# Low part of each weight unit: four GpSimd operations of a quarter each, in place of one

## The chip, the cores and the metric

One core of a Trainium2 chip runs the kernel in one launch. The metric is the device time in microseconds (us) from the start of the program to its end; lower is better. The program uses five engines that run side by side and meet only at semaphores: TensorE (PE, with its weight loads as PEld), VectorE (DVE), ScalarE (ACT), GpSimd (POOL) and SyncE (SP), which issues most of the transfers.

## The reference, cut to what matters

Two transformer-like blocks on 512 tokens of width 1024, all in float32. What matters here is that nearly all of the work is a matrix product of the activations with a weight matrix from memory:

```python
proj = rmsnorm(x, norm_mix) @ w_in                  # first block
y_a  = o @ w_branch_gla                             # o: gated linear attention, both directions
x    = x + merged @ w_out
gate, up = split(rmsnorm(x, norm_ffn) @ w_ffn_in)
x    = x + (silu(gate) * up) @ w_ffn_out
proj = modulated(rmsnorm(x, norm_g)) @ w_in_2       # second block
y    = sig(g_a) * (o_a @ w_branch_a) + sig(g_b) * (o_b @ w_branch_b)
x    = x + gate * (y @ w_out_2)
```

`o_a` is a dilated attention of 8 heads, `o_b` a gated recurrence of 8 heads (called HGRN below).

## The kernel before, in words

**Weights come in 112 units.** A unit is 128 partitions by 2048 float32 in most cases: 8 slices of the contraction by 256 output columns, which make two output tiles of 128x512. Sixteen units of the feed-forward's second product have 1408 columns and make one tile, two units have 1024. Three buffers hold two units each (`raw`, `whi`, `wlo`; unit u lies in slot u % 2).

**Each product is made of three.** TensorE reads operands in a format with fewer bits than float32, so weights and activations are split into a high part and a low part, and a tile is hi x hi + lo x hi + hi x lo (`pe_tile`, L428 to L430; `unit_as_ready`, L1679 to L1681; `pe_values`, L440 to L442). The split of a weight unit goes through three engines:

1. SP loads the unit into `raw` (L493, L498, L550), once the low part of the unit two before is made (`raw_free`, L419).
2. ACT copies `raw` to `whi`, which rounds it (`split_hi`, L409), once PE is done with the unit two before. ACT does this in a fixed place among its other work.
3. POOL makes `wlo = raw - whi` (`split_lo`, L413), once `s_unit_hi` says that the high part is there, and raises `s_unit_lo`.

PE waits for `s_unit_lo` ahead of the unit's first tile, so it starts no product of a unit before all of its low part is there. After the first few microseconds POOL does almost nothing else: its program is two single units, a cast of the masks (L1646) and loops over units (L1647, L1652).

**The order of the work is written by hand, engine by engine.** Each engine has a list of its own, in the order of the source, and semaphores join them. VectorE's part that the steps below touch:

- Start: for eight pieces of the decay, add (L1151), subtract (L1155) and a scan (L1160) in turn, then the lower bounds (L1165 and on). ACT waits for these before it evicts the first head's q (L685), which PE waits for at L440.
- Pooling branch: L1313 makes the low part of the attention output (two tiles from SBUF), L1310 evicts a tile of the pooled product; they alternate, and PE waits for the banks that L1310 frees (L1863).
- Branch merge: L1318 evicts, L1321 adds `gbm`, ACT rounds (L803), L1323 makes the low part. The same pattern stands at L1595, L1598, L1600 in the second block.
- Norm: L1131 scales, ACT rounds, L1126 (first) or L1123 (second) makes the low part, for which PE waits slice by slice.
- HGRN loop: a run of 28 operations on `hb` and `hw` (L1498, L1499, L1508, L1509), then L1552 and L1557 finish the head before (`ob`), and L1514 makes `hqe`. In PE's list (`hg_iteration`) two units are used for each head: tiles 0 and 1 from the first, then a wait for the second, tile 2, the scores, tile 3 and the outputs.

Of the kernel before, what the change touches and what calls it, by code (L numbers as in the profile page):

```python
# [24 lines left out]
NEG_INF = -1e30  # L25
EPS = 1e-6
LEVELS = 7
BW = 640

# [37 lines left out]
def shape_constants():  # L68
# [4 lines left out]
    masks = [(s // CHUNK == t // CHUNK) & (s <= t), (s // CHUNK == t // CHUNK) & (s > t)]  # L73
    for lev in range(LEVELS):
        half = 1 << lev
# [9 lines left out]

    dist = np.arange(BW) - (P - 1)
    n = np.maximum(dist, 0).astype(f)
# [3 lines left out]
    bucket = np.where(dist < exact, np.maximum(dist, 0), np.minimum(large, N_BUCKETS - 1))  # L91
    count = np.zeros(BW, np.int64)
    for window, dil in PATTERNS:
        count += (dist >= 0) & (dist <= window) & (dist % dil == 0)
    hot = np.zeros((N_BUCKETS + 1, BW), f)
    hot[bucket, np.arange(BW)] = count > 0
    hot[N_BUCKETS] = np.where(count > 0, np.log(np.maximum(count, 1)), NEG_INF)
# [3 lines left out]
def build(nc, inp, out):  # L101
    f32, f32r, u8 = mybir.dt.float32, mybir.dt.float32r, mybir.dt.uint8
    ALU, ACT = mybir.AluOpType, mybir.ActivationFunctionType
# [5 lines left out]
    def at(name, kb, shape, dt=f32):  # L109
        return nc.alloc_sbuf_tensor_at(name, shape, dt, offset=BASE + int(kb * KB))  # L110

    raw = at("raw", 0, [P, 2, 16 * P])
    whi = at("whi", 16, [P, 2, 16 * P], f32r)
    wlo = at("wlo", 32, [P, 2, 16 * P], f32r)
# [9 lines left out]
    vcol = at("vcol", S0 + 1, [P, P])  # L124
    masks = at("masks", S0 + 1.5, [P, LEVELS + 3, P], u8)
    mod = at("mod", S0 + 2.75, [P, 24])
# [20 lines left out]
    vrow = at("vrow", A0 + 32, [P, P])  # L147
    hot = at("hot", A0 + 34, [N_BUCKETS + 1, BW])
    brow = at("brow", A0 + 37, [A_HEADS, BW])
    mask_src = at("mask_src", A0 + 88, [P, LEVELS + 3, P])  # L150
    wup = at("wup", A0 + 40, [2 * RANK, 2, L])
# [48 lines left out]
    hk, hb = at("hk", A0 + 64, [P, L]), at("hb", A0 + 66, [P, L])  # L200
    hw = at("hw", A0 + 68, [P, LEVELS, L])
    hqe, hkd = at("hqe", A0 + 82, [P, L]), at("hkd", A0 + 84, [P, L])
# [16 lines left out]
    with ctx:  # L219
# [3 lines left out]
        def sem(name):  # L223
            return ctx.enter_context(nc.semaphore(name))
# [132 lines left out]
        s_unit_lo = sem("unit_lo")  # L357
# [52 lines left out]

        def split_lo(pool, u, slot, n=16 * P):
            pool.wait_ge(s_unit_hi, u + 1)  # L412
            nc.gpsimd.tensor_tensor(wlo[:, slot, 0:n], raw[:, slot, 0:n], whi[:, slot, 0:n].bitcast(f32),  # L413
                                    ALU.subtract).then_inc(s_unit_lo, 1)

        def unit_count(u, slot):
            return 32 * (u // 2 + 1) if isinstance(u, int) else (u - slot) * 16 + 32
# [176 lines left out]
        def _(act):  # L594
# [368 lines left out]
            def hg_factors(g):  # L963
# [8 lines left out]
                    .then_inc(s_h_ex, 1)  # L972
                for lev in range(LEVELS):
                    act.wait_ge(s_h_df, g * 8 + 2 + lev)
# [111 lines left out]
        def _(dve):  # L1086
# [389 lines left out]
            def hg_factors(g):  # L1476
# [14 lines left out]

                for lev in range(LEVELS):
                    half = 1 << lev
# [133 lines left out]
        @block.gpsimd  # L1627
        def _(pool):
            nc.gpsimd.memset(vrow[:, :], 0.0).then_inc(s_vrow_zero, 1)
            nc.gpsimd.memset(wup[:, :, :], 0.0).then_inc(s_vrow_zero, 1)  # L1630
            nc.gpsimd.memset(relb[:, :], 1.0).then_inc(s_vrow_zero, 1)

            pool.wait_ge(s_vrow_zero, 3)
            pool.dma_start(relb[0:N_BUCKETS, :], inp["rel_bias_2"]).then_inc(s_bias_src, 16)
            pool.dma_start(hot[:, :], inp["hot"]).then_inc(s_bias_src, 16)
            pool.dma_start(mask_src[:, :, :], inp["masks"]).then_inc(s_mask_src, 16)
            e = inp["edge"]
            pool.dma_start(edge[:, :, :].rearrange("p g c -> p (g c)"),
                          bass.AP(tensor=e.tensor, offset=0, ap=[[0, P], [1, NG * 2 * PAD]])).then_inc(s_edge_in, 16)
            pool.dma_start(wup[0:RANK, 0, :], inp["w_decay_up_fwd"][0]).then_inc(s_wup_in, 16)  # L1640
            pool.dma_start(wup[RANK:2 * RANK, 1, :], inp["w_decay_up_bwd"][0]).then_inc(s_wup_in, 16)
            split_lo(pool, 0, 0, KT * P)
            split_lo(pool, 1, 1)
            split_lo(pool, 2, 0)
            pool.wait_ge(s_mask_src, 16)
            nc.gpsimd.tensor_copy(masks[:, :, :], mask_src[:, :, :]).then_inc(s_masks, 1)  # L1646
            with pool.Fori(1, (U_POOL - 1) // 2) as i:  # L1647
                split_lo(pool, i * 2 + 1, 1)
                split_lo(pool, i * 2 + 2, 0)
            split_lo(pool, U_POOL, 1, 4 * 2 * P)  # L1650
            for start, end, n in ((U_BR, U_FOUT, 16 * P), (U_FOUT, U_ATT, FT // 2 * P), (U_ATT, U_END, 16 * P)):
                with pool.Fori(0, (end - start) // 2) as i:  # L1652
                    split_lo(pool, i * 2 + start, 0, n)
                    split_lo(pool, i * 2 + start + 1, 1, n)
# [478 lines left out]
```

## Time and profile before

| | |
|---|---|
| runs | 1499.00, 1503.14, 1505.86 us; median 1503.14 us |
| profiled execution: span from first to last instruction | 1499.4 us |
| PE busy | 1428.9 us, 95% of the span |
| VectorE busy | 765.6 us, 51% |
| ScalarE busy | 581.7 us, 39% |
| GpSimd busy | 509.8 us, 34% |
| GpSimd, the subtract of L413 | 503.5 us in 112 operations |
| granted TensorE clock, mean over the span | 0.978 |

### The profile page before, as it was taken

Reading aid. Unit: us, or ns where it says so; the run is one execution under the profiler, and the core shown is the slowest. Engines: PE = TensorE matmul, PEld = TensorE weight load, DVE = VectorE, ACT = ScalarE, POOL = GpSimd, SP = SyncE. Lnnn points to the kernel's source line nnn. Section 1 sums busy time; section 2 is a strip of 40 time slices with the busy share of each in tenths; the row PEclk is TensorE's granted clock in tenths of the full one; section 3 lists DMA queues with packets and bytes.
Section 4 is the critical chain, followed back from the end, with each engine's and each line's share of the span. In section 5 each row is a group of like instructions: output and inputs, shape, how many; then the busy total and the mean of one; then the engine's idle time right before and its main releaser. Section 6 shows DMA issues by size and latency. Waiting matters only on the chain.

```text
span 1499.4 us, 18963 instructions
## 1 busy us (share of the span) xinstructions
PE 1428.9 (95%) x6940; PEld 1170.4 (78%) x6940; DVE 765.6 (51%) x1262; ACT 581.7 (39%) x769; POOL 509.8 (34%) x126
## 2 busy tenths in 40 slices
PE   7899999998997999999999799989999999999997
PEld 5788888886885888888888576657888888887886
DVE  4522331455736878878511534434677777502453
ACT  6442352432244222232222444444454445433233
POOL 4232322323332434434343332205232222343341
PEclk9999999999998999999999899989999999999999
DMA  6221212212433545454333152213222211122321
GB/s 202 64 84 57 84 33 79 85 43 89 149 100 83 142 131 158 131 140 136 111 97 105 28 141 70 70 29 85 56 57 76 63 56 56 57 84 84 113 84 56
DMA packets 201601, 133.72 MB, mean 89 GB/s; under 512 B 3479, under 2 KB 197768, under 8 KB 201558
## 3 DMA queue, kind: packets, MB, share of 16 engines
q1 hardware_dynamic: 200390, 130.68, 29.8%
q10 hardware_dynamic: 848, 1.60, 0.3%
q0 software_dynamic: 320, 0.84, 0.2%
q8 instruction: 30, 0.49, 0.1%
q14 instruction: 13, 0.11, 0.0%
HBM read 130.99 MB, written 2.12 MB: 89 GB/s over the span
## 4 chain that ended last, share of the span: by engine, by line
issue 70%; POOL 14%; PE 13%; ACT 1%; DMA 1%; POOLq 0%; SPq 0%; DVE 0%; ACTq 0%
POOL wlo L413 14%; PE acc L428 3%; PE acc L430 3%; PE acc L429 3%; PE acc L1679 1%; PE acc L1681 1%; PE acc L1680 1%; DMA xnat<-in_x_dram 1%; PE mid L2024 0%; ACT hhi L645 0%; PE mid L2084 0%; POOLq L1652 0%; ACT whi L409 0%; POOL masks L1646 0%; POOLq L412 0%
## 5 line engine op out<-in xcount | busy, mean ns | idle before, releaser
L413 POOL TENSOR_TENSOR wlo<-raw,whi 128x2048 fp32r<-128x2048 f32 (+2 forms) x112 | 503.5, 4496 | 961.0 <-ACT whi L409 961.0
L428 PE MATMUL acc<-hhi,whi 128*128 128x512 f32 x1216 | 486.5, 400 | 12.0 <-POOL wlo L413 12.0
L429 PE MATMUL acc<-hlo,whi 128*128 128x512 f32 x1216 | 475.3, 391 | 0.0
L430 PE MATMUL acc<-hhi,wlo 128*128 128x512 f32 x1216 | 475.0, 391 | 0.0
L428 PEld LDWEIGHTS acc<-hhi,whi 128*128 128x128 f32 x1216 | 229.0, 188 | 71.8 <-POOL wlo L413 14.6
L430 PEld LDWEIGHTS acc<-hhi,wlo 128*128 128x128 f32 x1216 | 229.1, 188 | 48.7
L429 PEld LDWEIGHTS acc<-hlo,whi 128*128 128x128 f32 x1216 | 229.3, 189 | 48.3 <-issue 2.9
L409 ACT ACTIVATE whi<-raw 128x2048 fp32r<-128x2048 f32 (+2 forms) x112 | 205.6, 1836 | 65.2 <-PE acc L430 45.4
L1344 DVE TENSOR_TENSOR ada<-ada 128x512 f32<-128x512 f32 x24 | 108.8, 4535 | 0.8
L428 PE MATMUL acc<-ahi,whi 128*128 128x512 f32 x176 | 68.7, 390 | 0.0
L429 PE MATMUL acc<-alo,whi 128*128 128x512 f32 x176 | 68.5, 389 | 0.0
L430 PE MATMUL acc<-ahi,wlo 128*128 128x512 f32 x176 | 68.5, 389 | 0.0
L825 ACT ACTIVATE ahi<-faa 128x512 f32 (+1 forms) x22 | 13.9, 632 | 121.2 <-DVE faa L1361 121.2
L1379 DVE TENSOR_TENSOR xres<-xres,acc 128x512 f32 (+1 forms) x16 | 11.0, 687 | 79.9 <-PE acc L430 79.9
L2024 PE MATMUL mid<-hw 128*128 128x64 f32 x448 | 50.9, 274 | 0.0
L2024 PEld LDWEIGHTS mid<-hw 128*128 128x128 f32 x448 | 50.7, 192 | 0.0
L440 PE MATMUL acc<-whi,hhi 128*128 128x256 f32 x128 | 37.6, 293 | 4.8 <-ACT gq L685 4.8
L1679 PE MATMUL acc<-hhi,whi 128*128 128x512 f32 x64 | 28.2, 441 | 12.9 <-DVE hlo L1126 6.4
L430 PEld LDWEIGHTS acc<-ahi,wlo 128*128 128x128 f32 x176 | 33.0, 188 | 7.0
L429 PEld LDWEIGHTS acc<-alo,whi 128*128 128x128 f32 x176 | 33.0, 188 | 6.8
L428 PEld LDWEIGHTS acc<-ahi,whi 128*128 128x128 f32 x176 | 33.0, 188 | 6.7
L441 PE MATMUL acc<-wlo,hhi 128*128 128x256 f32 x128 | 36.8, 287 | 0.0
(338 smaller groups left out, 1987.3 us busy)
## 6 DMA issues: line engine op xcount, KB each, us to landing
raw<-in_w_in_dram SPq DMA_DIRECT2D x57, 512.0 KB
raw<-in_w_in_dram SPq DMA_DIRECT2D x26, 1024.0 KB
raw<-in_w_ffn_in_dram SPq DMA_DIRECT2D x44, 512.0 KB
ada<-in_w_ada_dram SPq DMA_DIRECT2D x24, 512.0 KB, 3.8
raw<-in_w_ffn_out_dram SPq DMA_DIRECT2D x16, 704.0 KB
raw<-in_w_out_dram SPq DMA_DIRECT2D x8, 1024.0 KB
xnat<-in_x_dram SPq DMA_DIRECT2D x8, 512.0 KB, 7.0
raw<-in_w_branch_gla_dram SPq DMA_DIRECT2D x4, 1024.0 KB
```

Source lines behind the costliest of these rows:

```text
L409: nc.scalar.activation(whi[:, slot, 0:n], raw[:, slot, 0:n], ACT.Copy).then_inc(s_unit_hi, 1)
L413: nc.gpsimd.tensor_tensor(wlo[:, slot, 0:n], raw[:, slot, 0:n], whi[:, slot, 0:n].bitcast(f32), ALU.subtract).then_inc(s_unit_lo, 1)
L428: nc.tensor.matmul(acc[bank][:, :], h, xh[:, k, :], start=(k == 0), stop=False)
L429: nc.tensor.matmul(acc[bank][:, :], h, xl[:, k, :], start=False, stop=False)
L430: last = nc.tensor.matmul(acc[bank][:, :], lo, xh[:, k, :], start=False, stop=(k == nk - 1))
L440: nc.tensor.matmul(o, xh[:, k, xs], h, start=(k == 0), stop=False)
L441: nc.tensor.matmul(o, xh[:, k, xs], lo, start=False, stop=False)
L1344: V.tensor_tensor(w[:, 0:4, :], w[:, 0:4, :], w[:, 4:8, :], ALU.add).then_inc(s_ada_step, 1)
L1679: mm(o, whi[:, slot, js], xh[:, k, :], start=(k == 0), stop=False)
L1680: mm(o, whi[:, slot, js], xl[:, k, :], start=False, stop=False)
L1681: last = mm(o, wlo[:, slot, js], xh[:, k, :], start=False, stop=(k == nk - 1))
L2024: last = mm(right_halves(M[(n + 2) % 4][:, ts], n - 1), hw[:, n - 1, ts], right_halves(hw[:, n - 1, ts], n - 1), start=True, stop=True)
```

## The change

`split_lo` issues four subtracts, each on a quarter of the unit's columns, where it issued one on all of them. Only the last raises `s_unit_lo`, by one as before, and only the first waits for the high part.

```diff
 LEVELS = 7
+LOW_PIECES = 4
 BW = 640
...
         def split_lo(pool, u, slot, n=16 * P):
             pool.wait_ge(s_unit_hi, u + 1)
-            nc.gpsimd.tensor_tensor(wlo[:, slot, 0:n], raw[:, slot, 0:n], whi[:, slot, 0:n].bitcast(f32),
-                                    ALU.subtract).then_inc(s_unit_lo, 1)
+            step = n // LOW_PIECES
+            for c in range(0, n, step):
+                last = nc.gpsimd.tensor_tensor(wlo[:, slot, c:c + step], raw[:, slot, c:c + step],
+                                               whi[:, slot, c:c + step].bitcast(f32), ALU.subtract)
+            last.then_inc(s_unit_lo, 1)
```

The lists of PE, VectorE, ScalarE and SP are the same before and after, instruction by instruction, apart from line numbers (lines behind `split_lo` stand four further down). On POOL, these are the rows of the last loop, which makes the 42 units of the second block (attention, HGRN, gates, branches and output); before:

```order
L1652 UNCONDITIONAL_BRANCH
L1652 ISA
L413 TENSOR_TENSOR wlo<-raw,whi 128x2048 [waits unit_hi]
L412 REGISTER_ALU
L413 TENSOR_TENSOR wlo<-raw,whi 128x2048 [waits unit_hi]
L1652 REGISTER_ALU
L1652 COMPARE_AND_BRANCH
L219 UNCONDITIONAL_BRANCH
```

The same place of POOL's list after the change:

```order
L1656 UNCONDITIONAL_BRANCH
L1656 ISA
L416 TENSOR_TENSOR wlo<-raw,whi 128x512 [waits unit_hi]
L416 TENSOR_TENSOR wlo<-raw,whi 128x512 x3
L413 REGISTER_ALU
L416 TENSOR_TENSOR wlo<-raw,whi 128x512 [waits unit_hi]
L416 TENSOR_TENSOR wlo<-raw,whi 128x512 x3
L1656 REGISTER_ALU
L1656 COMPARE_AND_BRANCH
L220 UNCONDITIONAL_BRANCH
```

Each operation of 2048 columns has become a first one of 512, which waits, and three that wait for nothing. At the start of POOL's list stand the second and third unit, the cast of the masks and the first loop (first block's input product); before:

```order
L413 TENSOR_TENSOR wlo<-raw,whi 128x2048 [waits unit_hi] x2
L1646 CAST masks<-mask_src 128x1280 [waits mask_src]
L1647 UNCONDITIONAL_BRANCH
L1647 ISA
L413 TENSOR_TENSOR wlo<-raw,whi 128x2048 [waits unit_hi]
L412 REGISTER_ALU
L413 TENSOR_TENSOR wlo<-raw,whi 128x2048 [waits unit_hi]
```

After the change:

```order
L416 TENSOR_TENSOR wlo<-raw,whi 128x512 [waits unit_hi]
L416 TENSOR_TENSOR wlo<-raw,whi 128x512 x3
L1650 CAST masks<-mask_src 128x1280 [waits mask_src]
L1651 UNCONDITIONAL_BRANCH
L1651 ISA
L416 TENSOR_TENSOR wlo<-raw,whi 128x512 [waits unit_hi]
L416 TENSOR_TENSOR wlo<-raw,whi 128x512 x3
L413 REGISTER_ALU
L416 TENSOR_TENSOR wlo<-raw,whi 128x512 [waits unit_hi]
L416 TENSOR_TENSOR wlo<-raw,whi 128x512 x3
```

Nothing has moved past anything else; the cast stands behind four operations where it stood behind one.

## Rows read from the trace of the kernel before

**Rows 1.** The page: busy time, share of the span and instructions of each engine

```profile
PE 1428.9 (95%) x6940; PEld 1170.4 (78%) x6940; DVE 765.6 (51%) x1262; ACT 581.7 (39%) x769; POOL 509.8 (34%) x126
```

**Rows 2.** Waits of PE: waiter, releaser, us in total, times, longest

```profile
PE acc L428 <- POOL wlo L413: 12.0, 9, 2.3
```

**Rows 3.** Groups of POOL by shape: busy us, mean ns, idle before

```profile
L413 POOL TENSOR_TENSOR wlo<-raw,whi 128x2048 fp32r<-128x2048 f32 x94 | 446.6, 4752 | 870.9 <-ACT whi L409 870.9
...
L413 POOL TENSOR_TENSOR wlo<-raw,whi 128x1024 fp32r<-128x1024 f32 x2 | 4.7, 2370 | 15.6 <-ACT whi L409 15.6
```

**Rows 4.** Timeline, 28 to 37 us, POOL and DVE: start us, duration us

```profile
29.09 4.60 POOL L413 TENSOR_TENSOR wlo<-raw,whi 128x2048 fp32r<-128x2048 f32 x1 [2.22 <-ACT whi L409]
33.63 1.71 POOL L1646 CAST masks<-mask_src 128x1280 uint8<-128x1280 f32 x1
...
32.37 1.86 DVE L1155 TENSOR_TENSOR lt<-lt 128x512 f32<-128x512 f32 x1 [0.51 <-ACT lt L672]
```

**Rows 5.** Timeline, HGRN loop, second and last head: POOL, DVE, PE

```profile
1073.43 6.22 POOL L413 TENSOR_TENSOR wlo<-raw,whi 128x2048 fp32r<-128x2048 f32 x1 [25.36 <-ACT whi L409]
...
1074.79 0.43 DVE L1509 TENSOR_TENSOR hw<-hw,hq 128x256 f32<-128x256 f32 x1
...
1076.05 4.16 DVE L1557 TENSOR_TENSOR ob<-hsq,hz 128x512 f32 x1 [0.17 <-DVE hsq L1552]
1080.13 0.68 DVE L1514 TENSOR_TENSOR hqe<-hqe,hq 128x512 f32<-128x512 f32 x1
...
1079.71 0.50 PE L428 MATMUL acc<-hhi,whi 128*128 128x512 f32 x1 [1.18 <-POOL wlo L413]
...
1280.68 6.22 POOL L413 TENSOR_TENSOR wlo<-raw,whi 128x2048 fp32r<-128x2048 f32 x1 [19.22 <-ACT whi L409]
```

**Rows 6.** PE by stretches: us, PE busy (instructions), granted clock, DMA share, GB/s

```profile
1043.60:1048.60 5.00, 5.00 (x15) 0.66 0.73 201
1079.71:1084.71 5.00, 5.00 (x22) 1.00 0.71 197
```

**Rows 7.** Timeline of PE, HGRN loop, first head

```profile
1043.60 0.50 PE L428 MATMUL acc<-hhi,whi 128*128 128x512 f32 x1 [2.25 <-POOL wlo L413]
```

**Rows 8.** Timeline, 47 to 63 us, start: POOL, DVE, PE

```profile
48.03 5.09 POOL L413 TENSOR_TENSOR wlo<-raw,whi 128x2048 fp32r<-128x2048 f32 x1 [12.69 <-ACT whi L409]
...
48.68 5.53 DVE L1160 TENSOR_TENSOR_SCAN b_all<-rst,lt 128x512 f32<-128x512 f32 x1
...
62.34 0.55 PE L440 MATMUL acc<-whi,hhi 128*128 128x256 f32 x1 [4.83 <-ACT gq L685]
```

**Rows 9.** Timeline, 355 to 362 us, pooling branch: POOL, DVE, PE

```profile
355.91 4.54 POOL L413 TENSOR_TENSOR wlo<-raw,whi 128x2048 fp32r<-128x2048 f32 x1 [9.35 <-ACT whi L409]
...
356.38 4.62 DVE L1313 TENSOR_TENSOR hlo<-o_all,hhi 128x512 fp32r<-128x512 f32 x1 [1.51 <-ACT hhi L797]
...
361.72 0.80 PE L1863 MATMUL acc<-phi,whi 128*128 128x512 f32 x1 [4.92 <-DVE gbm L1310]
```

**Rows 10.** Timeline, 469 to 476 us, first norm: DVE, PE

```profile
470.11 4.72 DVE L1126 TENSOR_TENSOR hlo<-nht,hhi 128x512 fp32r<-128x512 f32 x1 [0.25 <-ACT hhi L623]
...
474.88 0.74 PE L1679 MATMUL acc<-hhi,whi 128*128 128x512 f32 x1 [2.69 <-DVE hlo L1126]
```

**Rows 11.** Timeline, 852 to 859 us, second norm: PE

```profile
857.84 0.50 PE L1679 MATMUL acc<-hhi,whi 128*128 128x512 f32 x1 [1.47 <-DVE hlo L1123]
```

**Rows 12.** Timeline, 697 to 705 us, feed-forward: POOL, PE

```profile
697.01 4.61 POOL L413 TENSOR_TENSOR wlo<-raw,whi 128x2048 fp32r<-128x2048 f32 x1 [6.45 <-ACT whi L409]
...
704.73 0.48 PE L428 MATMUL acc<-hhi,whi 128*128 128x512 f32 x1
```

**Rows 13.** Timeline, 383 to 390 us, branch merge: POOL, DVE, PE

```profile
384.13 4.60 POOL L413 TENSOR_TENSOR wlo<-raw,whi 128x2048 fp32r<-128x2048 f32 x1 [11.10 <-ACT whi L409]
...
384.29 4.99 DVE L1321 TENSOR_TENSOR sig_ga<-sig_ga,gbm 128x512 f32<-128x512 f32 x1
...
388.81 0.47 PE L428 MATMUL acc<-hhi,whi 128*128 128x512 f32 x1
```

## The prediction

> **What bounds the kernel now.** I read the page's engine shares first, then the waits of PE, then the timelines of the places where PE waits. PE is busy for 1428.9 us of the 1499.4 [rows 1], so the time goes down only where PE idles now, and up wherever PE is made to wait longer. POOL is busy for a third. Its own work is not the limit: PE waits for L413 only nine times, 12.0 us in all [rows 2], and that is the one place where POOL stands directly on the path.
>
> What POOL does to VectorE weighs more. In [rows 4] the subtract on POOL runs from 29.09 to 33.69. L1155 on VectorE, which reads two tiles from SBUF, starts at 32.37 and ends at 34.23, which is 0.54 behind POOL's end. So a VectorE operation with two SBUF inputs that is issued during a POOL operation waits for that operation's end and then takes some 0.55. It goes the other way as well. In [rows 5] POOL is issued at 1073.43 while VectorE runs its row of L1508 and L1509; the last of these ends at 1075.22, and POOL ends at 1079.65, 4.43 later, which is about its length when nothing is in its way (4.54, [rows 9]). Seven HGRN units look like this, from 1073.43 to 1280.68, and their 6.22 is a wait of some 1.7 and then the work. One engine has the way to SBUF, the other waits for the whole operation.
>
> **What the change does, part by part.**
>
> *More operations.* 112 subtracts become 448, none wider than 512 columns. The mean is 4752 ns for 2048 columns, with such waits in it, and 2370 for 1024 [rows 3]; the clean 4540 against 2370 makes 2.12 ns a column and leaves about 0.2 us that doesn't shrink with the width. If all of that came again for each quarter, a unit would last 0.6 longer, and if POOL hides it all behind the operation before, 0. The cast in [rows 4] is issued 0.06 before the subtract ends, so part is hidden. I take 0.2 us a unit, ends 0 and 0.6. It costs time only where PE is waiting for POOL: nine units [rows 2], and a few that are just in time, for which I put 1.0 us together.
>
> *A turn for VectorE between the quarters.* This is the large effect. [rows 4] show one such boundary: POOL had the cast issued at 33.63, before the subtract's end at 33.69, and VectorE's waiting L1155 still went first (it ended at 34.23, the cast at 35.34). I take that as the rule: a waiting VectorE operation goes in at the next boundary. It then waits for a quarter (4.5 / 4 = 1.1 us) where it waited for up to 4.5. In exchange POOL's unit is later by what VectorE does in between.
>
> *What is won.* Four places where PE waits for VectorE and VectorE was held by POOL:
> - Start: the scan L1160, issued at 48.68, is held by POOL to 53.12 and ends at 54.21; PE then idles 4.83 for the head's q, which comes behind this scan and two more [rows 8]. POOL gets the way at about 48.65, when the L1155 before is done; a first quarter ends near 49.75, so this scan ends 3.3 earlier, but the next two now meet a quarter each (some 0.8 each). Won: 1.7 (ends 0 and 4.4, the whole hold).
> - Pooling branch: L1313 takes 4.62, to 0.55 behind POOL's end, then L1310 frees the bank on which PE waits 4.92 [rows 9]. Four of these pairs now share the way with four quarters, so the first comes 3.4 earlier and the sixth 2.0. PE then works in short bits, which may keep its clock low into the next unit; I put 1.0 (ends 0 and 3.4).
> - First norm: PE idles 2.69 for an L1126 that took 4.72 [rows 10]; after that VectorE's later slices meet the other quarters, but PE has these in hand. Won: 2.7 (ends 1 and 4).
> - Second norm: idle 1.47 [rows 11]. Won: 1.1 (ends 0 and 1.5).
> Small bits elsewhere, 0.5. Together 7.0, with ends of 1 and 13.
>
> The feed-forward units hold VectorE too, but PE doesn't wait there, and I cost this at nothing: the cover is POOL's end at 701.62 against PE's start at 704.73 [rows 12], 3.1 us, and what can come in between is three VectorE operations, 0.56 or less each, and the 0.2: 1.9. With that cover gone it would be the same price as in the branch merge below.
>
> *What is lost.* In the HGRN loop PE waits 1.18 for the odd unit [rows 5], so all that delays POOL there delays PE. L1557 is issued at 1076.05, during the first quarter (1075.2 to about 1076.3). Now it sits out the whole unit; with the change it goes in behind the first quarter. L1514 follows it with no break, so POOL doesn't get in between (as it didn't in the row of L1508 and L1509). Behind POOL's end at 1079.65 the pair ends at 1080.21 and 1080.81: 1.16 us that now come ahead of three quarters. With 0.2 for the operations that is 1.36 a unit, seven times: 9.5. The first HGRN unit and an attention unit, the other two of the nine, pay 0.2 each: 0.4. That L1557 ends 3 us sooner helps nobody on the path: its followers have slack, and the next odd unit again waits for the row of L1508 and L1509, whose start hangs on PE's scores.
>
> In the branch merge POOL ends at 388.73 and PE starts at 388.81 [rows 13]; L1321 and, behind ACT, L1323 (two SBUF inputs as well) would go in between: 2 x 0.56 + 0.2 - 0.08 = 1.24. The same pattern stands once more in the second block (POOL at 1414.57): 2.5 for both.
>
> So far 9.5 + 0.4 + 1.0 + 2.5 - 7.0 = +6.4 us.
>
> *The clock.* In the first HGRN head PE idled 2.25 before the unit [rows 7], and behind it the granted clock falls to 0.66 of full speed in the mean of the next 5 us, which means part at 1.2 GHz: 15 matmuls where the same stretch behind an idle of 1.18 holds 22 at 1.00 [rows 6]. Seven matmuls of 5 / 22 = 0.227 us are 1.6 us. Behind the 2.69 of [rows 10] the clock fell too, as the 0.74 of its first matmul shows beside 0.50. The new idle of the seven heads, 1.18 + 1.36 = 2.54, lies between these two. It needn't fall each time; I take four of seven, 6.4 us (ends 0 and 11.2).
>
> Sum: +12.8 us. The profiled execution has only its span of 1499.4; the runs have a median of 1503.1, 3.7 more, and I add the difference to the median: **1516 us**.
>
> **A rule that speaks the other way.** The row on the boundary in [rows 4] is a single case, and the cast there has a wait of its own in front. The Trainium skill, page "SBUF — State Buffer", section "Who interferes with whom", says that the pair of ports which VectorE shares with GpSimd is held for a whole instruction and that issue order decides who blocks. If the quarters count as issued when POOL's queue has them, all four are ahead of L1557, and the rule gives the first rival below; the one boundary in this trace agrees with the other reading.
>
> **The rivals.**
> 1. *The quarters keep the way among themselves*, as VectorE's row of L1508 and L1509 does [rows 5]. Then neither the wins nor the pair's 1.16 come about, PE's new idle is about 1.4, under the 2.25 that cost clock, and only the operations are paid: 9 x 0.2 + 1.0 = 2.8, at 0.6 each 6.4. Time 1506, not slower. For it: POOL too issues its next operation before the end of the last. Against it: [rows 4]. What decides is whether L1557 starts at the end of the first quarter or of the last. Chance 0.20.
> 2. *The pair goes in, but the clock holds* in nearly all heads: +6.4, 1509.5. The only idle known between 1.47 and 2.69 that stands by itself lost it. Chance 0.20.
> 3. *The wins come out at their upper ends*: 13 against 13.4 lost without the clock, 1503, and a little faster if the operations cost nothing. It needs the start and the pooling branch to be bound by the held operation alone, which the alternating scans and evictions there speak against. Chance 0.10.
>
> The forecast has 0.50.
>
> **How the numbers follow.** The forecast's own range is 1511 to 1522 (no clock loss beyond two heads, or all seven, and the cost of the operations between its ends). With the rivals from 1502 up, the range is 1502 to 1522, and about 2 in 10 stay outside. A change of 0.5%, 7.5 us, is what a measurement of this kernel can tell from none. Slower by more: nearly all of the forecast and a third of the second rival, 0.55. Within: the first rival, most of the second and of the third, 0.38. Faster by more: what is left of the third, 0.07.
>
> **What would show it.** Right: in the HGRN loop L1557 lasts some 0.7 to 0.9 instead of 4.16, the four quarters span about 7.6 from issue to end instead of 6.22, PE's idle ahead of tile 2 is near 2.5, and some heads run at the lower clock behind it; the idle in [rows 10] is gone and that in [rows 8] under 3.5. Wrong: L1557 still ends behind the fourth quarter (rival 1); the clock at 1.0 behind each idle (rival 2); an idle of PE in the HGRN loop that hasn't grown although L1557 goes in early would mean that I misread what POOL waits for there.

## The result, and the profile after

The changed kernel takes **1525.49 us** (median of 4 runs, 1520.12 to 1527.08) against 1503.43 for the kernel before (4 runs, 1499.0 to 1505.86). The ratio is 1.0143, 95% interval 1.012 to 1.0167: slower by 22.1 us. The forecast was 1516 with a range to 1522, so the direction was right and the size lies outside. The profiled execution took 1526.52 us with a span of 1524.7, which is 25.3 more than the span of before.

The page of the changed kernel, busy time by engine; it answers to [rows 1]:

```profile
PE 1442.0 (95%) x6940; PEld 1177.7 (77%) x6940; DVE 687.5 (45%) x1262; ACT 581.1 (38%) x769; POOL 598.1 (39%) x462
```

VectorE's busy time is 78 us less for the same 1262 operations, which stand still behind GpSimd for less time, and GpSimd's is 88 more. Neither sets the time. PE has the same 6940 matmuls and is busy 13 us longer: it ran more of them at the lower clock (0.971 granted in the mean of the span, 0.978 before). The waits of PE, one row, and GpSimd's groups by shape, two rows ([rows 2, 3]); then one undisturbed unit of GpSimd's in each kernel, before and after:

```profile
PE acc L432 <- POOL wlo L416: 26.2, 15, 2.6
```

```profile
L416 POOL TENSOR_TENSOR wlo<-raw,whi 128x512 fp32r<-128x512 f32 x376 | 524.1, 1426 | 819.2 <-ACT whi L410 819.2
...
L416 POOL TENSOR_TENSOR wlo<-raw,whi 128x256 fp32r<-128x256 f32 x8 | 5.6, 729 | 13.4 <-ACT whi L410 13.4
```

```profile
1310.97 4.59 POOL L413 TENSOR_TENSOR wlo<-raw,whi 128x2048 fp32r<-128x2048 f32 x1 [15.11 <-ACT whi L409]
```

```profile
1334.91 5.01 POOL L416 TENSOR_TENSOR wlo<-raw,whi 128x512 fp32r<-128x512 f32 x4 [20.73 <-ACT whi L410]
```

At this line PE now waits 15 times and 26.2 us for the low part instead of 9 times and 12.0. (It waits for it at one more place, which [rows 2] leave out: the first unit at the start, 3.7 us now and 0.9 before. PE only comes there sooner; its next matmul starts at 18.1 in both.) An undisturbed unit takes 5.01 instead of 4.59: three operations more cost 0.42, or 0.14 us each. The second HGRN head, which [rows 5] showed of before, in the order of time (GpSimd, VectorE and PE; line 1561 is the 1557 of before, 1518 the 1514):

```profile
1076.82 2.94 POOL L416 TENSOR_TENSOR wlo<-raw,whi 128x512 fp32r<-128x512 f32 x1 [24.89 <-ACT whi L410]
...
1078.18 0.41 DVE L1513 TENSOR_TENSOR hw<-hw,hq 128x256 f32<-128x256 f32 x1
...
1079.42 0.88 DVE L1561 TENSOR_TENSOR ob<-hsq,hz 128x512 f32 x1 [0.17 <-DVE hsq L1556]
...
1079.71 1.74 POOL L416 TENSOR_TENSOR wlo<-raw,whi 128x512 fp32r<-128x512 f32 x1
...
1080.22 1.77 DVE L1518 TENSOR_TENSOR hqe<-hqe,hq 128x512 f32<-128x512 f32 x1
...
1081.41 2.94 POOL L416 TENSOR_TENSOR wlo<-raw,whi 128x512 fp32r<-128x512 f32 x2
...
1084.40 0.50 PE L432 MATMUL acc<-hhi,whi 128*128 128x512 f32 x1 [2.47 <-POOL wlo L416]
```

L1513 is the last operation of VectorE's row. The first quarter ends at 1079.76, and L1561, which lasted 4.16 us before, now ends at 1080.30. Only then does the second quarter run, to 1081.45; then L1518, to 1081.99; then the last two. From issue to end the four last 7.53 instead of 6.22, and PE's idle ahead of tile 2 is 2.47 instead of 1.18. PE in the 5 us behind that idle, in the first, second and last head (us, busy and matmuls, granted clock, DMA share, GB/s; [rows 6] is the view of before):

```profile
1047.00:1052.00 5.00, 4.99 (x15) 0.66 0.72 201
1084.40:1089.40 5.00, 5.00 (x15) 0.66 0.72 202
...
1309.28:1314.28 5.00, 5.00 (x15) 0.66 0.67 208
```

The clock falls in every head, 15 matmuls instead of 22, where before it fell in the first alone. The last head's first matmul of tile 2, before and after:

```profile
1286.95 0.50 PE L428 MATMUL acc<-hhi,whi 128*128 128x512 f32 x1 [1.10 <-POOL wlo L413]
```

```profile
1309.28 0.50 PE L432 MATMUL acc<-hhi,whi 128*128 128x512 f32 x1 [2.39 <-POOL wlo L416]
```

From the second head to the last there are six heads: (1286.95 - 1079.71) / 6 = **34.54 us a head before**, (1309.28 - 1084.40) / 6 = **37.48 after**. Seven times 2.94 is 20.6 us, nearly the whole loss.

The rest of the program was compared by the first matmul of each of the 112 units, after against before. The difference grows by 1.8 up to unit 4, by 1.3 in three units of the first block's heads whose low part had come just in time (0.43 each), by 2 x 1.3 in the branch merges, by 1.6 in the feed-forward units of 1408 columns (54 to 69) and by 1.3 in an attention unit and the first HGRN head. It shrinks by 0.4 at the pooling branch, 1.2 at the first norm, 0.4 at the second and 2.1 in the second attention. With the 20.6 this makes 25.1 of the 25.3 of the spans. Each of these entries sets one execution against one, and the small ones are not safe: in the run below with quarters in HGRN's odd units only, whose program at the pooling branch is that of before, the unit behind that branch ran at the lower clock and cost 1.8 by itself.

### The profile page after: what moved, and what is told of

Read it like the earlier page. It is cut to its first block, busy times and chain, and to the rows that moved or that the text cites. A ratio compares the mean times of both kernels' runs of the same rounds, so it can differ in the third digit from the quotient of the medians.

```text
span 1524.7 us, 19299 instructions
## 1 busy us (share of the span) xinstructions
PE 1442.0 (95%) x6940; PEld 1177.7 (77%) x6940; DVE 687.5 (45%) x1262; ACT 581.1 (38%) x769; POOL 598.1 (39%) x462
## 4 chain that ended last, share of the span: by engine, by line
issue 61%; POOL 32%; PE 5%; DMA 1%; ACT 1%; POOLq 0%; SPq 0%; ACTq 0%; DVE 0%
POOL wlo L416 32%; PE acc L432 1%; PE acc L434 1%; PE acc L433 1%; DMA raw<-in_w_in_dram 1%; ACT hhi L649 0%; PE acc L1685 0%; PE acc L1683 0%; PE acc L1684 0%; PE mid L2088 0%; POOLq L1656 0%; ACT whi L410 0%; POOL masks L1650 0%; SPq L508 0%; POOLq L413 0%
## 5 line engine op out<-in xcount | busy, mean ns | idle before, releaser
L416 POOL TENSOR_TENSOR wlo<-raw,whi 128x512 fp32r<-128x512 f32 (+2 forms) x448 | 591.4, 1352 | 898.3 <-ACT whi L410 898.3
L433 PE MATMUL acc<-hlo,whi 128*128 128x512 f32 x1216 | 480.3, 395 | 0.0
L434 PE MATMUL acc<-hhi,wlo 128*128 128x512 f32 x1216 | 480.1, 395 | 0.0
L432 PEld LDWEIGHTS acc<-hhi,whi 128*128 128x128 f32 x1216 | 232.2, 191 | 88.0 <-POOL wlo L416 28.3
L1095 DVE MEMSET tick<- 1x1 f32 x104 | 6.1, 59 | 92.6 <-PE mid L2026 61.4
L1365 DVE TENSOR_TENSOR faa<-fsg,acc 128x512 f32<-128x512 f32 x22 | 15.1, 687 | 56.2 <-PE acc L434 56.2
L1348 DVE TENSOR_TENSOR ada<-ada 128x512 f32<-128x512 f32 x24 | 38.7, 1611 | 0.8
```

Source lines behind the costliest of these rows:

```text
L416: last = nc.gpsimd.tensor_tensor(wlo[:, slot, c:c + step], raw[:, slot, c:c + step], whi[:, slot, c:c + step].bitcast(f32), ALU.subtract)
L432: nc.tensor.matmul(acc[bank][:, :], h, xh[:, k, :], start=(k == 0), stop=False)
L433: nc.tensor.matmul(acc[bank][:, :], h, xl[:, k, :], start=False, stop=False)
L434: last = nc.tensor.matmul(acc[bank][:, :], lo, xh[:, k, :], start=False, stop=(k == nk - 1))
L1348: V.tensor_tensor(w[:, 0:4, :], w[:, 0:4, :], w[:, 4:8, :], ALU.add).then_inc(s_ada_step, 1)
L1365: V.tensor_tensor(faa[:, j, :], fsg[:, j, :], acc[bu][:, :], ALU.mult)\
```

## The experiments

All times stand beside runs of the kernel before on the same chip (1503.14 in the first four, 1503.43 in the last four). My theory after this reading: an HGRN head loses 0.4 to the added operations, 0.9 to the pair of vector operations (L1561 and L1518) that goes in between the quarters, and 1.6 to the clock that falls in the longer idle time. (The second expectation still splits the 1.3 of the first two as the prediction did, 1.16 for the pair.)

### Where the loss sits

```diff
+def split_lo(pool, u, slot, n=16 * P, pieces=LOW_PIECES):
...
-(U_ATT, U_END, 16 * P)
+(U_ATT, U_END, 16 * P, 1, 1)        # pieces of even and odd units
```

> Quarters stay in all units up to 69; the last loop of GpSimd's program (units 70 to 111: second attention, HGRN heads, gates, branch outputs, output) is back to one operation. My theory: the loss sits in the seven HGRN heads (in the trace of the change their units and tiles start 20.5 us later against before at the last than at the first), so this stands at 1505 to 1509 us. Rival, the added operations cost wherever they are: 70 of 112 units keep them, so some 63 per cent of the 22 us stay, 1517 us.

Measured: 1504.32 us, ratio 1.0005 (0.9989 to 1.002), just under what my theory said and far from 1517. Quarters in units 0 to 69 cost nothing, gains and losses taken together, that can be measured.

```diff
+LOW_PIECES = 1
...
+(U_HG, U_G2 + 2, 16 * P, 1, 4)
```

> One operation everywhere except the nine odd units 79 to 95 of the HGRN heads, which are made by quarters. My theory: 7 heads at 1.30 us for the later odd unit (the pair of vector operations 1.16, the rest operations) and 1.60 us for a fallen clock, +20 us: 1521 to 1525 us. Rival, the added operations cost wherever they are: 9 of 112 units, +2 us, 1505 us.

Measured: 1526.8 us, ratio 1.0146 (1.0117 to 1.0176). Nine units with quarters lose as much as 112. This is 1.8 over the range that I gave: in its trace some 4 us are lost ahead of the heads, in units that are those of before, 2.5 of them at the start. Second and last head, PE:

```profile
1085.67 0.50 PE L432 MATMUL acc<-hhi,whi 128*128 128x512 f32 x1 [2.49 <-POOL wlo L416]
...
1310.52 0.50 PE L432 MATMUL acc<-hhi,whi 128*128 128x512 f32 x1 [2.40 <-POOL wlo L416]
```

That is 37.48 us a head, as in the change.

This run also corrects a reading of mine. Its program at the start is that of before, and still it came to unit 4 2.5 us later. PE in the first 70 us of before, of the change and of this run:

```profile
0.00:70.00 70.00, 54.06 (x227) 0.90 0.42 127
```

```profile
0.00:70.00 70.00, 54.11 (x211) 0.88 0.43 127
```

```profile
0.00:70.00 70.00, 53.76 (x205) 0.88 0.43 127
```

The profiled execution of before was quick at the start by itself: from 20 to 35 us it has 56 matmuls, while eight of the ten profiled executions have 41, whatever the size of the pieces there. So the 1.8 us up to unit 4 are not shown to be the change's, and the 25.3 of the spans is about that much too large beside the 22.1 of the medians.

### What an HGRN head loses it to

```diff
 dve.wait_ge(s_h_t, g + 1)
+dve.wait_ge(s_unit_lo, g * 2 + U_HG + 6)    # ahead of L1561
```

> The change, with one wait more: VectorE starts the gating product of hg_final only when the odd unit of the head is done, so that neither it nor the product behind it can go in between the quarters. My theory: the odd unit comes 0.4 us later than before instead of 1.3, TensorE's idle time ahead of it is about 1.6 us instead of 2.5, and the clock holds as it did before at 1.2: the HGRN heads cost 7 x 0.4 = 3 us instead of 20.5, 1506 to 1510 us. If 1.6 us of idle is already enough for the clock to fall in every head: 1517 to 1520. Rival, the quarters keep their own time whatever VectorE does: 1525, no change.

Measured: 1506.44 us, ratio 1.0022 (1.001 to 1.0034). Quarters in all units, and 19 us of the 22 are gone. Its second head, GpSimd and VectorE (L1563 is the gating product), then PE in the first, second and last head, then the 5 us behind each:

```profile
1074.00 6.64 POOL L416 TENSOR_TENSOR wlo<-raw,whi 128x512 fp32r<-128x512 f32 x4 [23.29 <-ACT whi L410]
...
1080.79 0.69 DVE L1563 TENSOR_TENSOR ob<-hsq,hz 128x512 f32 x1 [4.35 <-POOL wlo L416]
1081.40 0.68 DVE L1518 TENSOR_TENSOR hqe<-hqe,hq 128x512 f32<-128x512 f32 x1
```

```profile
1045.79 0.50 PE L432 MATMUL acc<-hhi,whi 128*128 128x512 f32 x1 [2.62 <-POOL wlo L416]
...
1080.70 0.50 PE L432 MATMUL acc<-hhi,whi 128*128 128x512 f32 x1 [1.58 <-POOL wlo L416]
...
1290.45 0.50 PE L432 MATMUL acc<-hhi,whi 128*128 128x512 f32 x1 [1.50 <-POOL wlo L416]
```

```profile
1045.78:1050.78 5.00, 4.99 (x22) 1.00 0.71 199
1080.69:1085.69 5.00, 4.99 (x22) 1.00 0.73 203
1290.44:1295.44 5.00, 4.99 (x22) 1.00 0.68 208
```

With the pair behind the unit, four quarters last 6.64 from issue to end, 0.42 more than the 6.22 of before. A head takes (1290.45 - 1080.70) / 6 = 34.96, also 0.42 more. That is what the operations cost; the pair's share of the idle is 2.47 - 1.58 = 0.9.

```diff
 tile(base, 1, 0, 1, 4, h)
+if later(g):
+    for k in range(11):
+        mm(M[0][:, :], hhi[:, k % 8, 0:P], hhi[:, k % 8, :], start=True, stop=True)
 pe.wait_ge(s_unit_lo, u + 2)
```

> The change, with eleven 128x512 matmuls more per HGRN head from the second on, between tile 1 and the wait for the odd unit, into a bank that is free there; their results are used by nothing. They take the place of idle time, 11 x 0.23 us = 2.5 us. My theory (idle time is what lets the clock fall): the tiles behind the odd unit run at 0.39 us a matmul from the start in all heads, 7 x 1.6 = 11 us less than the change, 1512 to 1516 us, while TensorE's wait stays. Rival, the clock falls for another reason (the added GpSimd operations, or the work as a whole): 1525 us or slightly more, and the granted clock of these tiles is as low as in the change.

Measured: 1513.43 us, ratio 1.0062 (1.0041 to 1.0082), 12 us less than the change although it does more work. The first head (not filled), the second and the last:

```profile
1049.66:1054.66 5.00, 4.99 (x15) 0.66 0.74 202
1087.14:1092.14 5.00, 4.99 (x22) 1.00 0.72 201
1302.62:1307.62 5.00, 5.00 (x23) 1.00 0.69 204
```

```profile
1087.15 0.50 PE L432 MATMUL acc<-hhi,whi 128*128 128x512 f32 x1
...
1302.62 0.50 PE L432 MATMUL acc<-hhi,whi 128*128 128x512 f32 x1
```

The clock falls in the head that still has its idle time and in no other. A head takes 35.91: the clock was 37.48 - 35.91 = 1.57 of it, and 35.91 - 34.96 = 0.95 is the pair, measured a second way.

### Halves instead of quarters

```diff
+LOW_PIECES = 2
```

> Two halves instead of four quarters, everywhere. In the trace of the change the two products of the pair don't go in together: one goes in behind the first quarter, the other behind the second. With halves there is one place between two operations, so only the first product can go in; the second has to wait for the end of the unit. My theory: the odd unit comes 0.14 us (one operation more) and about 0.45 us (one product) later than before, 0.6 in each of seven heads, the idle time ahead of it is 1.8 us, between the 1.6 at which the clock held and the 2.25 at which it fell: 1506 to 1509 us if it holds, 1518 to 1520 if it falls. Rival, both products go in at the one place: 1.0 us a head, 2.2 us of idle, 1521 with the clock's share.

Measured: 1511.44 us, ratio 1.0052 (1.0033 to 1.0072), between the two cases named. The second head on VectorE, then PE ahead of the third and fourth head's tile 2, then the 5 us behind the idle in heads two to eight:

```profile
1075.66 1.98 DVE L1561 TENSOR_TENSOR ob<-hsq,hz 128x512 f32 x1 [0.17 <-DVE hsq L1556]
1077.57 2.84 DVE L1518 TENSOR_TENSOR hqe<-hqe,hq 128x512 f32<-128x512 f32 x1
```

```profile
1115.06 0.50 PE L432 MATMUL acc<-hhi,whi 128*128 128x512 f32 x1 [1.82 <-POOL wlo L416]
...
1151.84 0.50 PE L432 MATMUL acc<-hhi,whi 128*128 128x512 f32 x1 [1.83 <-POOL wlo L416]
```

```profile
1079.90:1084.90 5.00, 4.99 (x22) 1.00 0.71 200
1115.05:1120.05 5.00, 4.99 (x15) 0.66 0.72 200
1151.83:1156.83 5.00, 4.99 (x22) 1.00 0.73 198
1186.96:1191.96 5.00, 4.99 (x15) 0.66 0.74 203
1223.75:1228.75 5.00, 4.99 (x15) 0.66 0.72 197
1260.50:1265.50 5.00, 4.99 (x22) 1.00 0.68 209
1295.48:1300.48 5.00, 4.99 (x22) 1.00 0.66 207
```

As expected only the first product goes in, the second sits out the second half, and the idle is 1.8. The clock does neither of the two things I had named: it falls in three heads of seven and holds in four, behind 1.82 and 1.83 us of idle alike.

### Giving GpSimd its turn earlier

If the place of the unit in VectorE's row sets the price, the kernel before can gain too: its odd unit waited for the end of the second train.

```diff
 for lev in range(LEVELS):                   # hg_factors, second train
+    if lev == 4:
+        dve.wait_ge(s_unit_lo, g * 2 + U_HG + 4)
     dve.wait_ge(s_h_lex, g * 7 + lev + 1)
```

> The kernel before (one operation a unit), with one wait more on VectorE: in each HGRN head the last three of seven levels of the second train (the products on hw) start only when the head's odd unit is done. GpSimd then gets its turn at about 1073.5 instead of 1075.1 in the head of the rows, ends at 1078.05, and TensorE, done with tile 1 at 1078.47, doesn't wait. My theory (the place in the turn is what costs, not the size of the piece): 7 x 1.2 us of idle in the later heads, 2.25 us and the 1.6 us of a fallen clock in the first, 12 us less than before: 1490 to 1494 us. Rival, what VectorE is now late with (scores' factors, the gating product, hz) comes onto the path instead: 1503 us or more, with TensorE waiting in hg_scores.

Measured: **1491.11 us, ratio 0.9922 (0.9905 to 0.994)**. The second head, GpSimd, VectorE and PE, and the 5 us behind tile 2's start in the first and second head:

```profile
1071.73 4.62 POOL L413 TENSOR_TENSOR wlo<-raw,whi 128x2048 fp32r<-128x2048 f32 x1 [21.15 <-ACT whi L409]
...
1076.47 0.42 DVE L1510 TENSOR_TENSOR hw<-hw,hk 128x256 f32<-128x256 f32 x1 [4.96 <-POOL wlo L413]
...
1076.46 0.39 PE L430 MATMUL acc<-hhi,wlo 128*128 128x512 f32 x1
1076.69 0.39 PE L428 MATMUL acc<-hhi,whi 128*128 128x512 f32 x1
```

```profile
1043.60:1048.60 5.00, 5.00 (x23) 1.00 0.75 208
1076.68:1081.68 5.00, 5.00 (x24) 1.00 0.75 207
```

The unit runs as soon as it is issued, 4.62 instead of 6.22, and PE goes from tile 1 to tile 2 without a gap. The 5 us that VectorE waits cost nothing that shows. The same wait with quarters in all units:

```diff
 LOW_PIECES = 4
...
+    if lev == 4:
+        dve.wait_ge(s_unit_lo, g * 2 + U_HG + 4)
```

> The change with the same wait on VectorE ahead of the last three levels of its second train. The pair then stands behind the odd unit and cannot go in between its quarters. My theory: the odd unit ends at about 1078.5 as before's clock has it, 0.43 us later than with one operation, and TensorE waits for nothing or 0.1 us: the 20.5 us of the seven heads go, and with them the 1.2 us a head that before had, and the first head's 2.25 and 1.6: 1491 to 1496 us. Rival, quarters cost of themselves: 1503 or more.

Measured: 1497.58 us, ratio 0.9954 (0.9936 to 0.9973): 28 us less than the change, 6.5 more than the run with whole units and 1.6 over the range I gave. Without the pair between them and without the fallen clock, quarters still cost their operations: (1281.35 - 1078.88) / 6 = 33.75 us a head, from these rows,

```profile
1078.88 0.50 PE L432 MATMUL acc<-hhi,whi 128*128 128x512 f32 x1
...
1281.35 0.50 PE L432 MATMUL acc<-hhi,whi 128*128 128x512 f32 x1
```

against 33.34 with whole units. Seven times 0.41 is 2.9 of the 6.5. Of what is left, the traces show 1.6 in the feed-forward units of 1408 columns and 2.2 in the second attention, where the clock fell at two places at which it held in the change. At the first of them, ahead of an attention unit (72), the idle time is 2.15 in both; these are the 5 us behind it in the change and in this run:

```profile
881.01:886.01 5.00, 5.00 (x22) 1.00 0.74 204
```

```profile
878.73:883.73 5.00, 5.00 (x15) 0.67 0.74 204
```

Last, whole units with that wait, and quarters only where the trace of the change showed a gain:

```diff
+split_lo(pool, U_BR, 0, 16 * P, 4)          # unit 24
+(U_FIN, U_FIN + 2, 16 * P, 4, 4)            # units 32, 33
+(U_ATT, U_HG, 16 * P, 1, 4)                 # odd units 71 to 77
```

> As the run above, and quarters in the units alone where the trace of the change showed a gain: 24 (behind the pooling branch), 32 and 33 (first norm), and the odd ones of 70 to 77 (second norm, second attention). My theory: 12 us from the turn, and 1 to 4 us from the quarters (about 2 in the attention loop, 1.2 at the first norm, at the pooling branch 2.0 of idle against 1.6 of clock): 1487 to 1492 us. Rival, the gains of the quarters in the trace of the change were one execution's own: the same time as the run above.

Measured: **1487.87 us, ratio 0.9894 (0.9878 to 0.991)**, the fastest of all. It lies 3.2 us under the run with whole units, as the gains of the change would have it, but the two intervals touch (0.9905 to 0.994), so that the quarters' own share is likely, not settled. Between the two traces 0.7 us of a difference of 3.4 stands at the start, where the programs are the same; 0.4 comes at the pooling branch, 1.2 at the first norm and 1.1 at the second norm and in the attention.

The heads of all runs together:

| kernel | us a head | idle of PE, heads 2 to 8 | heads of seven with a fallen clock | time, us |
|---|---|---|---|---|
| before | 34.54 | 1.10 to 1.25 | 0 | 1503.4 |
| quarters up to unit 69 only | 34.54 | 1.07 to 1.26 | 0 | 1504.3 |
| change | 37.48 | 2.39 to 2.58 | 7 | 1525.5 |
| quarters in HGRN's odd units only | 37.48 | 2.40 to 2.58 | 7 | 1526.8 |
| change, pair held back | 34.96 | 1.50 to 1.69 | 0 | 1506.4 |
| change, idle filled | 35.91 | filled | 0 | 1513.4 |
| halves | 35.93 | 1.67 to 1.85 | 3 | 1511.4 |
| before, turn given | 33.34 | none | 0 | 1491.1 |
| before, turn given, some quarters | 33.34 | none | 0 | 1487.9 |
| change, turn given | 33.75 | under 0.1 | 0 | 1497.6 |

## Why the prediction was right in direction and wrong in size

**The mechanism held.** All signs named for the HGRN loop came: L1561 lasts 0.88, the unit spans 7.53 (7.6 said), PE's idle is 2.47 (2.54 said), and the clock falls behind it. The first rival fell: the quarters do not keep the way among themselves. The Trainium skill, page "SBUF — State Buffer", section "Who interferes with whom", lets issue order decide who blocks. Read by the queue's order, which gave that rival, the trace of the change disagrees: L1561, issued at 1079.42, ran ahead of three quarters. Read by the starts that the trace records, it agrees there, since the second quarter starts at 1079.71, but not in VectorE's row: the first quarter starts at 1076.82, and the row goes on up to L1513 at 1078.18 before it.

**The step that failed is "I take four of seven"** in the part on the clock. It fell in seven of seven, here and in the run with quarters in the HGRN units only, which at 1.6 a head is 4.8 us more than I put. The idle of 2.5 was forecast well, in part by luck (see the operations below); I priced as a coin toss what 2.25 and 2.69 us of idle had both done in the one trace. The halves show where it is one: behind 1.67 to 1.85 us it fell in three heads of seven. The second rival (the clock holds) fell with it.

**The wins, "Together 7.0", were too large**, and this is the other half of the miss. The start was put at 1.7, and between the two executions compared it shows nothing, since one and the same start came out 2.5 us apart in two executions (before, and quarters in HGRN's odd units only). The other runs show a small gain. PE's idle for the head's q is 3.52 or 3.53 in all five with quarters at the start (under 3.5 said) and 4.69 to 4.83 in the four with whole units. Without the quick one of before, PE's work behind that idle starts at 62.99 to 64.00 us with quarters and at 63.75 to 64.70 with whole units: 0.6 apart in the mean, with ranges that overlap. The pooling branch was put at 1.0 and gave 0.4: PE reached the next unit 2.0 earlier, and that unit, at the lower clock (0.63 us a matmul), gave 1.6 of it back. The first norm gave 1.2 of 2.7 (the idle of [rows 10] is gone, but three new ones behind it are 1.5 together), the second 0.4 of 1.1. The second attention, which I had inside "small bits", gave 2.1. That makes 4.1 without the start, in this one pair of executions. The 2.1 is not borne out by the other runs: from the first tile behind the second norm to the first HGRN tile the change takes 143.63 and before 144.79 (with 0.9 inside that an attention unit lost), but whole units there, in the run with quarters up to unit 69, took 142.77, and quarters, in the run with the idle filled and in the change with the turn given, 146.95 and 146.99. The third rival (all wins at their upper ends) fell with this.

**Operations.** Taken at 0.2 a unit, measured 0.42, inside the ends of 0 and 0.6. **The pair** was put at 1.16 and measured 0.9. Of this the reason was wrong too: I wrote that GpSimd would not get in between the two products, as in VectorE's train. It does: L1518 waits for the second quarter too. The errors cancel: 1.36 said for pair and operations, 2.47 - 1.18 = 1.29 measured.

**At nothing** I costed the feed-forward units. That held for those of 2048 columns (units 34 to 53 show no difference), not for the 16 of 1408, which cost 1.6 together in every run that has quarters there. The branch merges were right: 1.24 each said, 1.28 and 1.35 measured.

On the spans the sum of +12.8 thus misses 12.5: 4.8 of clock, 3.5 between a start put at -1.7 and one that shows +1.8, 1.2 of the other wins (5.3 said, 4.1 found), 1.6 of feed-forward units; the rest is under 1 each. Without the start's own 1.8, which the medians don't have, the clock is nearly half of it. The range's top had counted the clock in all seven heads, but with the wins at their middle; by the prediction's own upper ends (6.4 and 11.2, and 0.4 more for the operations in each of nine units) it would have been 1524 instead of 1522.

## What to carry to other kernels

Cutting an operation into pieces gives each engine that waits for the shared way a turn between the pieces; look at who takes that turn, and whether the matrix engine waits for the one that gives it up. Where it does, a wait on the other engine that lets the needed operation go first can be the better tool: one such wait on VectorE gave 12 us here, and four pieces lost 22. And an idle time of TensorE costs its own length and, where the clock falls behind it, some more (1.6 us here), so price both when a gap grows past one at which the trace already shows the clock fall.

## What the hardware showed that I had not expected

- Turns are not even. VectorE's row of 0.42 us operations lets no GpSimd operation in (GpSimd's first quarter, issued at 1076.82, lasts 2.94 instead of 5.01 / 4 = 1.25 and ends 1.17 after the row does), while a waiting VectorE operation goes in behind each quarter.
- The length of an idle time alone doesn't decide whether the granted clock falls. Behind 1.07 to 1.69 us it held in 21 heads of 21 (heads two to eight of before, of quarters up to unit 69, and of the change with the pair held back), behind 1.67 to 1.85 it fell in 3 of 7 (halves). Behind 2.20 or more it fell in 20 heads of 21: the first head of the run with the pair held back idled 2.62 and kept 1.00. Ahead of attention unit 72 it held behind 2.15 in the change and fell behind 2.15 in the change with the turn given. What else decides was not tried.
- Matmuls whose results nobody uses made the changed kernel 12 us faster, by holding the clock at 2.4 GHz (1.00 behind the filled idle time, 0.66 behind the unfilled one) through a wait.
